# Expert layer of a two-layer diffusion backbone: GpSimd subtracts for the down weights, and the indirect additions of a pass are issued between chunks of the next

## Chip, cores, metric

One core of one Trainium2 chip runs the whole program. The metric is the device time in microseconds (us); lower is better.

## What is computed

The network has two layers over 1024 tokens of width 1024. Layer 0 is a mixer (windowed attention and gated MLP) with a dense SwiGLU; layer 1 is a pooling mixer with a mixture of experts, top 2 of 8. The change is in the mixture of experts:

```python
def _moe_swiglu(h, w_router, w_gate, w_up, w_down):
    ...
    order = jnp.argsort(flat_e)
    token_of = order // TOP_K
    xs = tok[token_of]
    group_sizes = jnp.bincount(flat_e, length=N_EXPERTS).astype(jnp.int32)
    g = lax.ragged_dot(xs, w_gate, group_sizes)
    u = lax.ragged_dot(xs, w_up, group_sizes)
    y = lax.ragged_dot(jax.nn.silu(g) * u, w_down, group_sizes)
    y = y * weights.reshape(-1)[order][:, None].astype(y.dtype)
    out = jax.ops.segment_sum(y, token_of, num_segments=n)
```

Gate and up weights of an expert are 1024 x 3584, its down weights 3584 x 1024, all fp32.

## The kernel before

`expert_mlp_phase` (L1657) serves both layers: with `table is None` as the dense MLP (prefix `ffn`), with a table as the experts (prefix `moe`). The routing phase ahead of it fills the table: up to 11 passes, each one expert and up to 512 of its tokens, padded to one of a few widths. This input makes nine passes that do work, of widths 128, 256, 352, 336, 128, 336, 144, 304 and 288, in this order.

A pass walks over 14 chunks (C) of 256 hidden columns. For each chunk SyncE loads 1 MB each of gate, up and down weights into double buffers (`raw_g`, `raw_u`, `raw_d`). The products are made as fp32r in parts: ScalarE rounds the raw weights to the upper part (`round_g`, `round_u`, `round_d`, all L2129), VectorE subtracts it from the raw weights to get the lower part (`rest_g`, `rest_u`, `rest_d`, all L2280), which lies in the place of the raw weights. TensorE multiplies upper by upper, upper by lower and lower by upper.

TensorE's order is hidden(0), hidden(1), down(0), hidden(2), down(1) and so on, at the end down(12), down(13), with the next pass's token rows transposed among the last products (`turn_rows`, L1956), then the result turned back (`turn_result`, L2029). `hidden` makes gate and up products into PSUM; ScalarE applies silu, VectorE multiplies (`whole`, L2316) and splits the hidden values; `down` makes eight blocks of the result in four PSUM banks, which VectorE adds to `y_t` (`add`, L2336).

There are three forms of a pass: wide (256 to 512 columns), narrow (144 or 160, where both halves of the tokens go through in one product and VectorE adds the halves, L2292), and a pass of few (128 tokens), where the weights are the moving operand (`hidden_few` L2034 with products at L2047 to L2049, `down_few` L2062 with L2080 to L2082) and the hidden values are turned by TensorE (`turn_few`, L2059). In a pass of few VectorE's order per chunk is `whole_few` (L2350), `rest_u` of c + 1, `rest_d` of c, `rest_few` (L2355), `rest_g` of c + 2. ScalarE's is silu, `round_d` of c, the rounding of the hidden values, `round_g` and `round_u` of c + 2. Each width has code of its own on TensorE, ScalarE and VectorE, to which the engine branches by the pass's width.

`down` and `down_few` wait for `d_split` (the lower part of the down weights is made) and `h_split` (the hidden values are split). `d_rounded` counts ScalarE's upper parts.

GpSimd does no arithmetic here, but tiny copies and indirect DMAs. In a pass p it waits until the result rows of p - 1 are stored, names the rows (`name_rows`: row numbers and weights of this pass, L2581 and L2583), fetches the token rows of pass p + 1 (`fetch`: four tiles, a copy at L2569 and an indirect DMA at L2572 each), and when the result tiles `y_out` are weighted by ScalarE and VectorE (`y_left`, `y_right`), it adds them to memory with four indirect accumulating DMAs, each waiting for the one before (`scatter_result`, L2587). The next phase starts when all are stored.

Of the kernel before, what the change touches and what calls it, by code (L numbers as in the profile page):

```python
# [36 lines left out]
KD = D // P  # L37
# [1619 lines left out]
def expert_mlp_phase(nc, name, shape, weights, columns, ident, rows_of, y_rows, table, aside=None, gate_row=None, results=None, y_out=None, last_stored=None, x_rows=None):  # L1657
# [19 lines left out]
    with ctx:  # L1677
# [206 lines left out]
        def _(pool):  # L1884
# [16 lines left out]

            def scatter_result(p):


                for t in range(TILES_PASS):
                    if t:
                        pool.wait_ge(y_stored[t - 1], p * 16 + 16 + S0)
                    pool.wait_ge(y_left, p * TILES_PASS + t + 1 + O0)
                    pool.wait_ge(y_right, p * TILES_PASS + t + 1 + O0)
                    pool.sem_inc(scattered, 1)  # L1910
                    results.add(pool, t, y_out[:, t, :]).then_inc(y_stored[t], 16)

            def one_pass(p):
                if table is not None:
                    for t in range(TILES_PASS):
                        pool.wait_ge(y_stored[t], p * 16 + S0)
                    results.name_rows(pool, p).then_inc(weighed, 1)
                    pool.wait_ge(weighed, p + 1)
                if has_next(p):
                    fetch(p + 1)  # L1920
                if aside and p == 0:
                    for to, rows in aside:
                        pool.dma_start(to, rows).then_inc(aside_ld, 16)
                if table is None:
                    add_result(p)
                else:
                    scatter_result(p)

            if table is not None:
# [3 lines left out]
                for t, rows in enumerate(results.spare_rows):  # L1933
                    pool.dma_start(rows, y_out[:, t, :]).then_inc(y_stored[t], 16)
            each_pass(pool, one_pass)
            if aside:
# [324 lines left out]
        def _(dve):  # L2261
# [26 lines left out]
            def rest_d(p, c, par):  # L2288
                rest(p * C + c, par, raw_d, d_hi, d_lo, d_rounded, d_split)
# [68 lines left out]
            def pass_of_few(p):  # L2358
                dve.sem_inc(halves_added, 2 * C * FB)

                def step(c, par, rest_next=True):
                    whole_few(p, c, par)
                    rest_u(p, c + 1, 1 - par)
                    rest_d(p, c, par)
                    rest_few(p, c, par)
                    if rest_next:
                        rest_g(p, c + 2, par)
# [18 lines left out]
            def one_pass(p, width, narrow):  # L2386
# [7 lines left out]
                def step(c, par, share=2, rest_next=True):  # L2394
# [25 lines left out]
                    if share:  # L2420
                        for db in range(2, 5):
                            add(p, c - 1, db, cols, share == 1)
                    rest_d(p, c, par)
                    if share:
# [196 lines left out]
```

## Time and profile before

| | us |
|---|---|
| median of 3 runs | 3980.71 (3975.57 to 3989.97) |
| profiled execution, its own time | 3975.54 |
| its span, first to last instruction | 3973.8 |
| TensorE busy in the span | 3619.2 (91%) |
| VectorE busy | 2265.7 (57%) |
| ScalarE busy | 1699.4 (43%) |
| GpSimd busy | 186.9 (5%) |

The expert passes lie between about 1585 and 3947 us of the span. The page's line by slices shows TensorE at nine tenths or more in nearly all of them; its mean granted clock over the span is 0.959 of full speed. In the tables PE is TensorE, PEld its weight loads, DVE VectorE, ACT ScalarE, POOL GpSimd and SP SyncE. A time in square brackets behind an instruction is how long the engine sat idle before it, and what ended that; "issue" is idle time in which it waited for nothing that the profile shows.

### The profile page before, as it was taken

How to read it: one execution, taken by the hardware profiler on the slowest of the kernel's cores; microseconds unless marked ns; L12 is line 12 of the kernel's file. 1: busy time of each engine (PE TensorE's matmuls, PEld its weight loads, DVE VectorE, ACT ScalarE, POOL GpSimd, SP SyncE). 2: the span in 40 equal slices, each digit the busy share in tenths (PEclk: the TensorE clock that was granted, in tenths of full speed). 3: DMA queues.
4: the chain of work that ended last, by engine and by line, in shares of the span. 5: the costliest groups of instructions: out<-in, count | busy, mean ns of one | idle time of the engine just before them, and what ended most of it. 6: DMA issues, size and time to landing. Idle time of an engine off the chain costs nothing. (4 is left out here: it accounts for less than half of the span.)

```text
span 3973.8 us, 61167 instructions
## 1 busy us (share of the span) xinstructions
PE 3619.2 (91%) x22552; PEld 3315.3 (83%) x22553; DVE 2265.7 (57%) x2990; ACT 1699.4 (43%) x1994; POOL 186.9 (5%) x195
## 2 busy tenths in 40 slices
PE   7988897999999964989999989989999999998994
PEld 4985556888888852989999989988899898998994
DVE  3518843444444464767655555557555697665664
ACT  4236624222322153755443343346543565444443
POOL 0000001000000001010010010000100101001000
PEclk8999998999999987999999999999999999999997
DMA  5115425222422143975453454359643566545544
GB/s 175 33 67 205 176 104 204 95 95 95 117 95 95 42 137 131 350 250 189 168 170 127 148 150 148 137 159 364 201 147 138 177 246 198 180 159 161 181 158 144
DMA packets 408781, 627.95 MB, mean 158 GB/s; under 512 B 17982, under 2 KB 331966, under 8 KB 408588
## 3 DMA queue, kind: packets, MB, share of 16 engines
q1 hardware_dynamic: 389820, 557.22, 40.4%
q0 software_dynamic: 18480, 67.38, 6.4%
q8 instruction: 88, 1.44, 0.1%
q10 hardware_dynamic: 288, 1.05, 0.1%
q14 instruction: 105, 0.86, 0.1%
HBM read 579.46 MB, written 46.15 MB: 157 GB/s over the span
## 5 line engine op out<-in xcount | busy, mean ns | idle before, releaser
L2280 DVE TENSOR_TENSOR moe_gu_lo<-moe_raw_gu_lo,moe_gu_hi 128x2048 fp32r<-128x2048 f32 x254 | 580.6, 2286 | 160.2 <-ACT moe_gu_hi L2129 155.5
L2129 ACT ACTIVATE moe_gu_hi<-moe_raw_gu_lo 128x2048 fp32r<-128x2048 f32 x254 | 485.9, 1914 | 272.1 <-DMA moe_raw_gu_lo<-in_moe_w_gate 227.4
L1969 PE MATMUL moe_g<-moe_x,moe_gu_hi 128*128 128x336 f32 (+4 forms) x1344 | 415.4, 309 | 32.9 <-issue 23.8
L2336 DVE SCALAR_TENSOR_TENSOR moe_y_t<-moe_y,moe_cols,moe_y_t 128x288 f32<-128x288 f32 (+4 forms) x728 | 372.7, 536 | 106.5 <-PE moe_y L1971 105.5
L1969 PE MATMUL moe_y<-moe_h,moe_d_hi 128*128 128x336 f32 (+4 forms) x1344 | 411.7, 306 | 4.0 <-DVE moe_y_t L2332 4.0
L1970 PE MATMUL moe_g<-moe_x,moe_gu_hi 128*128 128x336 f32 (+4 forms) x1344 | 415.0, 309 | 0.0
L1971 PE MATMUL moe_g<-moe_x,moe_gu_lo 128*128 128x336 f32 (+4 forms) x1344 | 413.8, 308 | 0.0
L1970 PE MATMUL moe_u<-moe_x,moe_gu_hi 128*128 128x336 f32 (+4 forms) x1344 | 410.4, 305 | 0.0
L1970 PE MATMUL moe_y<-moe_h,moe_d_hi 128*128 128x336 f32 (+4 forms) x1344 | 410.4, 305 | 0.0
L1971 PE MATMUL moe_y<-moe_h,moe_d_lo 128*128 128x336 f32 (+4 forms) x1344 | 409.7, 305 | 0.0
L1971 PE MATMUL moe_u<-moe_x,moe_gu_lo 128*128 128x336 f32 (+4 forms) x1344 | 409.6, 305 | 0.0
L1969 PE MATMUL moe_u<-moe_x,moe_gu_hi 128*128 128x336 f32 (+4 forms) x1344 | 409.5, 305 | 0.0
L2316 DVE TENSOR_TENSOR moe_h_full<-moe_h_full,moe_u 128x336 f32<-128x336 f32 (+4 forms) x168 | 80.4, 479 | 489.9 <-PE moe_u L1971 487.1
L2280 DVE TENSOR_TENSOR moe_d_lo<-moe_raw_d_lo,moe_d_hi 128x2048 fp32r<-128x2048 f32 x126 | 287.7, 2284 | 10.2 <-ACT moe_d_hi L2129 10.2
L1969 PEld LDWEIGHTS moe_g<-moe_x,moe_gu_hi 128*128 128x128 f32 x1344 | 257.7, 192 | 35.2 <-issue 35.2
L2161 ACT ACTIVATE moe_h<-moe_h_full 128x336 fp32r<-128x336 f32 (+5 forms) x196 | 87.0, 444 | 460.8 <-DVE moe_h_full L2316 460.7
L1970 PEld LDWEIGHTS moe_g<-moe_x,moe_gu_hi 128*128 128x128 f32 x1344 | 257.9, 192 | 0.0
L1971 PEld LDWEIGHTS moe_g<-moe_x,moe_gu_lo 128*128 128x128 f32 x1344 | 257.4, 192 | 0.0
L1969 PEld LDWEIGHTS moe_y<-moe_h,moe_d_hi 128*128 128x128 f32 x1344 | 253.3, 188 | 4.5 <-DVE moe_y_t L2332 4.5
L1970 PEld LDWEIGHTS moe_y<-moe_h,moe_d_hi 128*128 128x128 f32 x1344 | 253.4, 189 | 0.0
L1970 PEld LDWEIGHTS moe_u<-moe_x,moe_gu_hi 128*128 128x128 f32 x1344 | 253.4, 189 | 0.0
L1971 PEld LDWEIGHTS moe_u<-moe_x,moe_gu_lo 128*128 128x128 f32 x1344 | 253.3, 188 | 0.0
(368 smaller groups left out, 8098.7 us busy)
## 6 DMA issues: line engine op xcount, KB each, us to landing
moe_raw_gu_lo<-in_moe_w_gate SPq DMA_DIRECT2D x127, 1024.0 KB, 4.9
moe_raw_gu_lo<-in_moe_w_up SPq DMA_DIRECT2D x127, 1024.0 KB
moe_raw_d_lo<-in_moe_w_down SPq DMA_DIRECT2D x126, 1024.0 KB
att_w_mod<-in_w_ada SPq DMA_DIRECT2D x20, 2048.0 KB, 7.8
ffn_raw_gu_lo<-in_ffn_w_gate SPq DMA_DIRECT2D x22, 1024.0 KB, 5.5
ffn_raw_gu_lo<-in_ffn_w_up SPq DMA_DIRECT2D x22, 1024.0 KB
ffn_raw_d_lo<-in_ffn_w_down SPq DMA_DIRECT2D x22, 1024.0 KB
mod_w<-in_w_ada SPq DMA_DIRECT2D x4, 2048.0 KB, 10.6
```

What stands on the lines that cost most here:

```text
L1969: pe.matmul(bank[:, 0:width], wh, moving[:, 0, 0:width], start=start, stop=False)
L1970: pe.matmul(bank[:, 0:width], wh, moving[:, 1, 0:width], start=False, stop=False)
L1971: return pe.matmul(bank[:, 0:width], wl, moving[:, 0, 0:width], start=False, stop=stop)
L2129: act.activation(hi[par][:, :, :], raw[par][:, :, :], ACT.Copy).then_inc(rounded, 1)
L2161: act.activation(h[par][:, f, 0, 0:width], h_full[:, f, 0:width], ACT.Copy).then_inc(h_rounded, 1)
L2280: dve.tensor_tensor(lo[par][:, :, :], raw[par][:, :, :], hi[par][:, :, :].bitcast(F), ALU.subtract).then_inc(split, 1)
L2316: dve.tensor_tensor(h_full[:, f, 0:width], h_full[:, f, 0:width], up, ALU.mult)\
L2336: dve.scalar_tensor_tensor(y_t[:, db, 0:cols], y_ps[db % 4][:, 0:cols], gate, y_t[:, db, 0:cols], ALU.mult, ALU.add).then_inc(y_added, 1)
```

## The change

GpSimd makes the lower parts of the down weights in the expert passes (`lower_d`), in VectorE's place; the dense MLP keeps `rest_d` on VectorE. GpSimd's order in a pass becomes: chunk 0's lower part, scatter of tile 0 of pass p - 1, chunk 1's, tile 1, and so on to tile 3; chunk 4's; naming of the rows; then the lower parts of chunks 5 to 8 with the token rows of the next pass fetched tile by tile behind each; then chunks 9 to 13. Pass 0 has no scatter; the last pass that ran is scattered behind the loop.

```diff
--- before.py
+++ after.py
@@ -1899,32 +1899,49 @@
                     done = last_stored if p == passes - 1 else y_stored
                     pool.dma_start(y_rows(p, t), y_out[:, t, :], accum_op=ALU.add).then_inc(done[t], 16)
 
-            def scatter_result(p):
-
-
-                for t in range(TILES_PASS):
-                    if t:
-                        pool.wait_ge(y_stored[t - 1], p * 16 + 16 + S0)
-                    pool.wait_ge(y_left, p * TILES_PASS + t + 1 + O0)
-                    pool.wait_ge(y_right, p * TILES_PASS + t + 1 + O0)
-                    pool.sem_inc(scattered, 1)
-                    results.add(pool, t, y_out[:, t, :]).then_inc(y_stored[t], 16)
-
-            def one_pass(p):
-                if table is not None:
-                    for t in range(TILES_PASS):
-                        pool.wait_ge(y_stored[t], p * 16 + S0)
-                    results.name_rows(pool, p).then_inc(weighed, 1)
-                    pool.wait_ge(weighed, p + 1)
+            def scatter(p, t):
+
+
+                if t:
+                    pool.wait_ge(y_stored[t - 1], p * 16 + 16 + S0)
+                pool.wait_ge(y_left, p * TILES_PASS + t + 1 + O0)
+                pool.wait_ge(y_right, p * TILES_PASS + t + 1 + O0)
+                pool.sem_inc(scattered, 1)
+                results.add(pool, t, y_out[:, t, :]).then_inc(y_stored[t], 16)
+
+            def lower_d(p, c):
+
+                n, par = p * C + c, c % 2
+                pool.wait_ge(d_rounded, n + 1)
+                pool.tensor_tensor(d_lo[par][:, :, :], raw_d[par][:, :, :], d_hi[par][:, :, :].bitcast(F), ALU.subtract)\
+                    .then_inc(d_split, 1)
+
+            def dense_pass(p):
                 if has_next(p):
                     fetch(p + 1)
                 if aside and p == 0:
                     for to, rows in aside:
                         pool.dma_start(to, rows).then_inc(aside_ld, 16)
-                if table is None:
-                    add_result(p)
-                else:
-                    scatter_result(p)
+                add_result(p)
+
+            def expert_pass(p, first=False):
+
+
+                for t in range(TILES_PASS):
+                    lower_d(p, t)
+                    if not first:
+                        scatter(p - 1, t)
+                lower_d(p, TILES_PASS)
+                for t in range(TILES_PASS):
+                    pool.wait_ge(y_stored[t], p * 16 + S0)
+                results.name_rows(pool, p).then_inc(weighed, 1)
+                pool.wait_ge(weighed, p + 1)
+                pool.wait_ge(x_turned, p * KD + X0)
+                for t in range(TILES_PASS):
+                    lower_d(p, TILES_PASS + 1 + t)
+                    rows_of(pool, p + 1, t, x_rows[:, t, :]).then_inc(x_loaded, 16)
+                for c in range(2 * TILES_PASS + 1, C):
+                    lower_d(p, c)
 
             if table is not None:
                 fetch(0)
@@ -1932,7 +1949,18 @@
                 pool.wait_ge(scattered, 1)
                 for t, rows in enumerate(results.spare_rows):
                     pool.dma_start(rows, y_out[:, t, :]).then_inc(y_stored[t], 16)
-            each_pass(pool, one_pass)
+            if table is None:
+                each_pass(pool, dense_pass)
+            else:
+                expert_pass(0, True)
+                with pool.Fori(1, passes) as p:
+                    width_no = pool.value_load(table[0:1, 1, bass.ds(p, 1)], min_val=0, max_val=len(WIDTHS))
+                    with pool.If(width_no > 0):
+                        expert_pass(p)
+                        pool.nop()
+                ran = pool.value_load(table[0:1, 0, 15:16], min_val=1, max_val=passes)
+                for t in range(TILES_PASS):
+                    scatter(ran - 1, t)
             if aside:
                 pool.wait_ge(aside_ld, 16 * len(aside))
 
@@ -2361,7 +2389,6 @@
                 def step(c, par, rest_next=True):
                     whole_few(p, c, par)
                     rest_u(p, c + 1, 1 - par)
-                    rest_d(p, c, par)
                     rest_few(p, c, par)
                     if rest_next:
                         rest_g(p, c + 2, par)
@@ -2420,7 +2447,8 @@
                     if share:
                         for db in range(2, 5):
                             add(p, c - 1, db, cols, share == 1)
-                    rest_d(p, c, par)
+                    if table is None:
+                        rest_d(p, c, par)
                     if share:
                         for db in range(5, KD):
                             add(p, c - 1, db, cols, share == 1)
```

## Rows read from the trace of the kernel before

**Rows 1.** Busy time by stretch: a pass of 352, of few, narrow
```profile
core 0: us, PE busy (x) PEld busy (x) DVE busy (x) ACT busy (x) POOL busy (x), PEclk, DMA share, GB/s
2050.00:2290.00 240.00, 240.00 (x1502) 240.00 (x1502) 135.61 (x158) 88.29 (x81) 0.00 (x0) 1.00 0.41 142
1640.00:1700.00 60.00, 60.00 (x427) 56.20 (x426) 51.46 (x34) 43.02 (x35) 0.00 (x0) 1.00 1.00 361
3220.00:3262.00 42.00, 41.65 (x309) 40.95 (x308) 40.62 (x60) 25.95 (x26) 0.00 (x0) 1.00 0.69 246
```

**Rows 2.** The page's costliest groups: busy us, mean ns, idle before, releaser
```profile
L2280 DVE TENSOR_TENSOR moe_d_lo<-moe_raw_d_lo,moe_d_hi 128x2048 fp32r<-128x2048 f32 x126 | 287.7, 2284 | 10.2 <-ACT moe_d_hi L2129 10.2
```

**Rows 3.** Timeline of GpSimd and VectorE: start us, duration us
```profile
1568.81 3.52 POOL L1931 MEMSET moe_y_out<- 128x4096 f32 x1
...
3162.95 1.64 POOL L2581 COPY row_now<-token_of 128x4 int32 x1 [6.16 <-DMA scratch_x<-moe_y_out,row_now]
3162.26 2.29 DVE L2280 TENSOR_TENSOR moe_d_lo<-moe_raw_d_lo,moe_d_hi 128x2048 fp32r<-128x2048 f32 x1
...
3173.42 0.19 POOL L2569 COPY token_now<-token_of 128x1 int32 x1
3173.43 0.94 DVE L2336 SCALAR_TENSOR_TENSOR moe_y_t<-moe_y,moe_cols,moe_y_t 128x288 f32<-128x288 f32 x2
```

**Rows 4.** Timeline of ScalarE and VectorE in the pass of 352
```profile
2139.62 1.90 ACT L2129 ACTIVATE moe_d_hi<-moe_raw_d_lo 128x2048 fp32r<-128x2048 f32 x1
...
2147.73 2.28 DVE L2280 TENSOR_TENSOR moe_gu_lo<-moe_raw_gu_lo,moe_gu_hi 128x2048 fp32r<-128x2048 f32 x1
...
2162.66 1.90 ACT L2129 ACTIVATE moe_d_hi<-moe_raw_d_lo 128x2048 fp32r<-128x2048 f32 x1
```

**Rows 5.** Timeline of TensorE and ScalarE at the joints between passes
```profile
1731.23 0.58 PE L1969 MATMUL moe_g<-moe_x,moe_gu_hi 128*128 128x256 f32 x1 [4.80 <-DVE moe_x L2342]
...
1990.55 0.66 PE L1969 MATMUL moe_g<-moe_x,moe_gu_hi 128*128 128x352 f32 x1 [4.22 <-issue]
...
2333.07 0.64 PE L1969 MATMUL moe_g<-moe_x,moe_gu_hi 128*128 128x336 f32 x1 [9.89 <-issue]
2338.31 1.28 ACT L2129 ACT_TABLE_LOAD   x1 [14.80 <-issue]
...
2668.30 0.69 PE L2059 MATMUL moe_u<-ident,moe_h_full 128*128 128x128 f32 x2 [7.41 <-DVE moe_h_full L2350]
...
3143.70 0.39 PE L1967 MATMUL moe_g<-moe_x,moe_gu_hi 128*128 128x288 f32 x1 [2.90 <-DVE moe_gu_lo L2280]
...
3639.50 0.60 PE L1969 MATMUL moe_g<-moe_x,moe_gu_hi 128*128 128x288 f32 x1 [7.03 <-issue]
```

**Rows 6.** Timeline of the first pass of few, one chunk
```profile
1650.21 0.40 PE L2080 MATMUL moe_y<-moe_d_hi,moe_h 128*128 128x512 f32 x1
1658.93 0.40 PE L2080 MATMUL moe_y<-moe_d_hi,moe_h 128*128 128x512 f32 x1
...
1652.35 2.29 DVE L2280 TENSOR_TENSOR moe_gu_lo<-moe_raw_gu_lo,moe_gu_hi 128x2048 fp32r<-128x2048 f32 x1
...
1652.22 1.92 ACT L2129 ACTIVATE moe_d_hi<-moe_raw_d_lo 128x2048 fp32r<-128x2048 f32 x1 [0.32 <-DMA moe_raw_d_lo<-in_moe_w_down]
```

**Rows 7.** Timeline of the last chunk of the second pass of few
```profile
2792.98 2.28 DVE L2280 TENSOR_TENSOR moe_d_lo<-moe_raw_d_lo,moe_d_hi 128x2048 fp32r<-128x2048 f32 x1
...
2795.95 0.63 PE L1956 MATMUL moe_g<-ident,moe_x_rows 128*128 128x128 f32 x4 [3.92 <-DVE moe_h L2355]
```

**Rows 8.** GpSimd's first scatter of pass 2; DMA queues in 2326:2328, then 2328:2329
```profile
2322.77 1.61 POOL L2587 DMA_INDIRECT scratch_x<-moe_y_out,row_now  x1 [290.88 <-DVE moe_y_out L2451]
...
q0 software_dynamic: 97, 0.39, 102.7%
...
q14 instruction: 3, 0.02, 13.9%
q8 instruction: 1, 0.02, 5.9%
```

## Prediction, made before the changed kernel was run

> **What bounds the kernel now.** I read the busy shares by stretch first. In the expert phase (from about 1560 us to the end of the last scatter near 3947) TensorE is filled in every steady stretch: 240.00 of 240 us in a pass of 352 columns, 60.00 of 60 in a pass of 128 tokens (pass "of few"), 41.65 of 42 in the narrow pass of 144 [rows 1]. VectorE, which the change relieves, is at 57%, 86% and 97% there. The pass of few has a second limit at the same height: its DMA share is 1.00. So relieving VectorE gives nothing in a steady stretch. What idle time TensorE has lies at the joints between passes, where the reader should look at the gaps and at who ended them [rows 5].
>
> **What the change takes from VectorE.** 126 subtractions (9 passes of 14 chunks) of 2.284 us, 287.7 us in all [rows 2]. By rows 1 this is worth 0 while TensorE is full; the narrow pass has VectorE nearest to its limit, but TensorE waits for nothing there either.
>
> **What it gives to GpSimd: the price of one subtraction.** No row shows a GpSimd operation on two tensors. The nearest rows: VectorE does it in 2.28 us [rows 2], the lower end; GpSimd writes 4096 elements per partition in 3.52 us [rows 3], 0.86 ns each, so one pass over 2048 elements is 1.76 us. With two reads one after the other and the write beside them it is 3.5 us, with all three apart 5.3 us. I take the middle, 4.4 us; the ends stay in the range. The Trainium skill (GPSIMD Engine Reference, section Elementwise, side-by-side cycle accounting) gives 4497 ns for such an operation of 2048 fp32 elements; with it the price below would be 0.1 us a chunk higher.
>
> **Is it hidden?** In a wide pass d_hi is ready about 3 us after hidden(c) ends (2139.62 + 1.90), and down(c) comes only after down(c-1) and hidden(c+1), one chunk of 23 us (d_hi at 2139.62, the next at 2162.66) after hidden(c) [rows 4]. 4.4 or 5.3 us vanish in that. For the last chunk there is no hidden(c+1): there VectorE made d_lo behind five additions, ending when down(12) ends; GpSimd starts at once and ends at the same time, and 16 transposes stand in front of down(13). Cost 0.
>
> **Who else is held.** This is what decides. The trace shows that a GpSimd instruction that reads SBUF stands still while VectorE runs a subtraction with two SBUF inputs: a copy that takes 0.19 us took 1.64 us when it began at 3162.95 inside VectorE's d_lo of 3162.26 to 3164.55, and ended with it. A copy that ran beside an addition out of PSUM (3173.42) took its 0.19 us [rows 3]. So there is a lock for two-input work, and additions from PSUM stand outside it. No row shows the reverse, VectorE held behind GpSimd, as GpSimd's reads are all short; I assume that it holds both ways. The Trainium skill (SBUF, State Buffer, section Who interferes with whom) says so: whichever starts first keeps the shared read interface for the whole instruction and the other fully blocks. Its rule speaks against the change.
>
> In the wide passes the lock costs nothing: GpSimd would run from 2141.7 to 2146.1, when VectorE only adds from PSUM; the next gu_lo began at 2147.73 [rows 4]. In the narrow pass VectorE's next gu_lo would be held some 0.5 us in each chunk, against the 2.2 us that it no longer spends on d_lo: 14 x 0 to 0.5 us, I take +2.
>
> In the pass of few it costs. One chunk is 8.72 us (down begins on TensorE at 1650.21 and at 1658.93 [rows 6]). Locked work in a chunk: two gu_lo at 2.20 us from start to start and 4.4 us on GpSimd, with the gating (0.35 us) between the two gu_lo: 2 x 2.20 + 0.35 + 4.4 = 9.2 us, more than 8.72. With the upper price it is 10.1, with 3.5 us 8.3, no loss. On top comes the order: rest_u and the rounding of d by ScalarE end up within 0.5 us of each other (rest_u begins 1652.35, d_hi is ready at 1652.22 + 1.92 = 1654.14, so 1.8 us of room now; VectorE slips by some 1.3 to 1.5 us, as rest_g has to wait for GpSimd ahead of it); I estimate that GpSimd takes the lock first in every fourth chunk; then the u half of the next chunk is about 3 us late. I take 0.5 + 0.5 = 1.0 us a chunk, 26 steady chunks in two such passes (pass 0 and pass 4): +26 (0 with 3.5 us; 26 x 1.9 = 49 with 5.3 us). Nothing is hidden there, since TensorE is full.
>
> The last chunk of these passes: TensorE waits 3.92 us, to 2795.95, for h_lo behind d_lo [rows 7]. h_lo comes 2.2 us earlier now, d_lo (from 2792.98) is 4.4 instead of 2.2 us after rest_u, and down_few waits for both ahead of its transposes: +1.5 us each, +3.
>
> **What moves: the scatters.** Now the four indirect additions of a pass are issued one behind the other right at the joint, the first of pass 2 at 2322.77 [rows 8]. The code of the next pass's width has to be fetched at the same moment: after the last transposes of pass 2 TensorE waits 9.89 us for "issue" (nothing but its next instruction), ScalarE 14.80 us [rows 5]. Between 2326 and 2328 only the scatter's queue moves packets, at 102.7% of the engines, and in the us after it three packets of instruction queue 14 and one of queue 8 come at once [rows 8]. The fetches stood behind the scatter. At the joint before 1990.55 the wait was 4.22 us [rows 5]; I take that as the price of the fetch when the scatter catches little of it. The change issues scatter t after d_lo of chunk t, so the first one comes about 20 us after the joint. What it gives back:
> - joint at 2333: 9.89 to 4.2, 5.7 us; at 3639: 7.03 to 4.2, 2.8 us;
> - joint at 2653: TensorE waits 7.41 us for VectorE's gating, behind ScalarE that came late by code; 5 us of it;
> - joint at 3130: 2.90 us for gu_lo, same cause, 3 us;
> - the smaller ones (1990, 3343, the first chunks at 1760 and 3160) 3 to 4 us together. The joints after the two passes of few wait for moe_x (4.80 us at 1731.23) and not for code, and give 0.
> Sum -20; below, if other loads also take their time, -8; above, with the first chunks' stalls gone, -30.
> What is late next is the fetch itself, 4.2 us.
>
> **What else GpSimd's queue now holds back.** The scatters wait behind lower_d(t), the naming of rows behind lower_d(4), the fetch of the next pass's tokens behind lower_d(5) to (8). Who waits for them: y_out is next written at the pass's end, and the rows are turned before the last down. 14 chunks of 8.7 us or more leave room: 0. In the pass of few each row fetch adds a copy that stands behind gu_lo (2.0 us), 0.8 us and an issue of 1.0 us in front of the next d_lo, and all four scatters now fall into the stretch where the DMA share is 1.00, while two of them used to lie at its joint: +4 together (0 to +8). The last pass's four scatters stay where they are, with nothing in front: 0. The dense phase keeps VectorE's d_lo: 0.
>
> **Sum.** 0 - 20 + 26 + 3 + 2 + 4 = +15, less 2 for the waits at the start of a pass of few that the added ones overlap: +13. The profiled execution took 3975.5 us (span 3973.8), so 3988.5; the median of the runs shown is 5.2 us above it, so I forecast 3993 us. What a measurement of this kernel can tell from no change is about 0.3%, 12 us; the sum stands at that border.
>
> **Rivals.**
> 1. VectorE isn't held by GpSimd, or hardly. For it: only the other direction is shown. Against: a lock has two sides. Then the passes of few lose nothing (GpSimd would end at 4.4 us after d_hi, just ahead of down) and the joints remain: 3980.7 - 20 + 3 = 3963. Chance 0.2.
> 2. GpSimd takes the lock ahead of rest_u in every second chunk of the passes of few. Price: the u half 3.1 us late in half of the chunks, 26 x (1.55 + 0.6) = 56 instead of 26 us: 4023, slower than before. It decides where ScalarE's d_hi is ready before VectorE is through with the gating; by the numbers above they come within 0.5 us. Chance 0.15.
> 3. The joints give nothing: the scatters, 20 us later, stand in front of the code of the chunk loop that is then fetched, or the fetches take 7 to 10 us by themselves. For it: a fetch queues behind a scatter wherever the scatter lies; against: a fetch inside a pass runs ahead of a TensorE that is full, with work queued for it. 3993 + 20 = 4013. Chance 0.15.
> 4. The additions from PSUM are held too (they read y_t from SBUF). Then down stalls once its four banks are full, 2 us in each of 98 chunks: +200, 4190. The copy at 3173.42 speaks against it. Chance 0.05.
> That the scatters don't move, or GpSimd doesn't do the work, can't be.
> My forecast's own case (3975 to 4010) has 0.45.
>
> **From these to the numbers.** Range 3957 to 4026: it leaves out rival 4, the far part of rival 2 and the tail of rival 1. Faster than 3969: most of rival 1 and a little of the forecast's case, 0.21; within 0.3%: 0.27; slower than 3993: half of the forecast's case and rivals 2 to 4, 0.52.
>
> **What would show each step.** GpSimd's d_lo near 4.4 us where VectorE adds; in the passes of few gu_lo durations or gaps that grow to 4 us beside it, the chunk at 9.7 instead of 8.72 us and TensorE waiting for d_lo or gu_lo; TensorE's "issue" waits at 2333 and 3639 down to about 4 us with no queue 0 packets there; wide passes unchanged in length. I am wrong if TensorE shows gaps inside wide passes (rival 4), if the chunk of few stays at 8.7 (rival 1), or if the joints stay at 7 to 10 us (rival 3).

## The result, and the profile after

The changed kernel takes 4003.98 us in the median (4001.38 to 4009.64) against 3980.71 (3975.57 to 3989.97): a ratio of 1.0057 [1.0045, 1.0069], about 23 us slower. The profiled execution took 4001.38 us with a span of 3999.6, against 3975.5 and 3973.8 before: 25.8 us more span to explain. Before's profiled execution is the fastest of its runs (5 us below the median) and that of the changed kernel the fastest of its own (3 us below), so a few us of difference between two profiles are within what runs vary by.

The page after: busy us of each engine, then the groups of the two subtractions (busy us, mean ns, idle before, releaser). The last line is the second of these groups on the page before.

```profile
PE 3626.1 (91%) x22552; PEld 3316.1 (83%) x22553; DVE 2092.5 (52%) x2864; ACT 1702.4 (43%) x1994; POOL 869.3 (22%) x321
...
L1916 POOL TENSOR_TENSOR moe_d_lo<-moe_raw_d_lo,moe_d_hi 128x2048 fp32r<-128x2048 f32 x126 | 598.7, 4752 | 1490.6 <-ACT moe_d_hi L2157 1490.4
L2308 DVE TENSOR_TENSOR moe_gu_lo<-moe_raw_gu_lo,moe_gu_hi 128x2048 fp32r<-128x2048 f32 x254 | 657.7, 2589 | 208.0 <-ACT moe_gu_hi L2157 207.0
...
L2280 DVE TENSOR_TENSOR moe_gu_lo<-moe_raw_gu_lo,moe_gu_hi 128x2048 fp32r<-128x2048 f32 x254 | 580.6, 2286 | 160.2 <-ACT moe_gu_hi L2129 155.5
```

VectorE gave up 126 operations and 287.7 us [rows 2], yet is busy only 173.2 us less. 77.1 of the missing us stand in the second group: the 254 subtractions for gate and up, which the change doesn't touch, grew from 580.6 us (2286 ns each) to 657.7 (2589 ns). They stood still beside GpSimd, the direction that no row of before could show.

Busy time by stretch, as [rows 1]: the first pass of few, the narrow pass, and the same 240 us of a pass of 352.

```profile
core 0: us, PE busy (x) PEld busy (x) DVE busy (x) ACT busy (x) POOL busy (x), PEclk, DMA share, GB/s
1590.00:1727.00 137.00, 126.23 (x855) 115.62 (x854) 100.33 (x56) 91.88 (x72) 92.28 (x24) 0.98 0.91 329
3180.00:3330.00 150.00, 141.57 (x1024) 139.22 (x1025) 120.04 (x195) 86.84 (x85) 73.81 (x24) 0.98 0.75 247
2050.00:2290.00 240.00, 240.00 (x1502) 240.00 (x1502) 113.85 (x145) 86.90 (x82) 62.22 (x22) 1.00 0.44 145
```

The wide pass is as full as before, with 62 us of GpSimd beside it at no cost. The other two have holes in TensorE now. From the first product of hidden(0) of a pass to the same in the next:

| stretch | before | after | difference |
|---|---|---|---|
| pass 0, few | 142.9 | 154.4 | +11.5 |
| pass 4, few | 155.0 | 165.3 | +10.3 |
| pass 6, narrow | 213.0 | 222.1 | +9.1 |
| passes 1, 2, 3, 5, 7, 8, each with the joint behind it | 1816.5 | 1810.1 | -6.4 |
| begin of the phase and tail | | | +1.3 |

What TensorE waited for in the phase (engine and line, released by: us in all, times, longest), first a line of before, then those of after:

```profile
PE moe_g L1969 <- issue: 23.8, 4, 9.9
...
PE moe_g L1997 <- issue: 20.9, 4, 8.6
...
PE moe_g L1984 <- POOL moe_d_lo L1916: 14.8, 3, 6.3
...
PE moe_y L2108 <- POOL moe_d_lo L1916: 10.9, 12, 1.2
...
PE moe_y L1995 <- DVE moe_y_t L2364: 7.9, 11, 1.2
```

The last three groups are new or much longer (the last was 2.6 us with a longest of 1.0 before); the wait for instructions at the joints fell only from 23.8 to 20.9 us.

One chunk and a half of the first pass of few, timeline of GpSimd, VectorE and one wait of TensorE (start us, duration us, [idle before <- releaser]):

```profile
1655.93 2.56 POOL L2600 DMA_INDIRECT moe_x_rows<-scratch_xn,token_now  x1 [0.81 <-POOL token_now L2597]
...
1658.51 4.61 POOL L1916 TENSOR_TENSOR moe_d_lo<-moe_raw_d_lo,moe_d_hi 128x2048 fp32r<-128x2048 f32 x1
...
1660.03 5.25 DVE L2308 TENSOR_TENSOR moe_gu_lo<-moe_raw_gu_lo,moe_gu_hi 128x2048 fp32r<-128x2048 f32 x1 [2.09 <-ACT moe_gu_hi L2157]
...
1663.07 2.26 POOL L2597 COPY token_now<-token_of 128x1 int32<-128x1 int32 x1
...
1663.18 0.50 PE L2108 MATMUL moe_y<-moe_d_hi,moe_h 128*128 128x512 f32 x1 [1.11 <-POOL moe_d_lo L1916]
...
1665.54 2.28 DVE L2308 TENSOR_TENSOR moe_gu_lo<-moe_raw_gu_lo,moe_gu_hi 128x2048 fp32r<-128x2048 f32 x1
...
1666.12 2.57 POOL L2600 DMA_INDIRECT moe_x_rows<-scratch_xn,token_now  x1 [0.80 <-POOL token_now L2597]
...
1668.71 4.62 POOL L1916 TENSOR_TENSOR moe_d_lo<-moe_raw_d_lo,moe_d_hi 128x2048 fp32r<-128x2048 f32 x1
```

GpSimd's subtraction takes 4.61 us. The gate half's gu_lo, released inside it at 1660.03, ends 5.25 us later, which is 2.2 us behind GpSimd's end at 1663.12: it was held for all of the rest. Then GpSimd is held in turn: a copy of one column takes 2.26 us and an issue 2.57, both beside a gu_lo. So from subtraction to subtraction GpSimd needs 1668.71 - 1658.51 = 10.20 us, and that is the length of the chunk. Down chunk to down chunk TensorE took 8.73 to 9.83 us in the first five intervals of pass 0, 10.11, 10.29, 10.08 and 10.27 where a row fetch lies between, 9.25, 9.27 and 9.08 after these, and 13.64 for the last one with the transposes behind it (before: 8.71 to 8.83 after a first one of 9.43, and 10.81).

The narrow pass, VectorE and GpSimd over one chunk:

```profile
3238.89 2.63 DVE L2364 SCALAR_TENSOR_TENSOR moe_y_t<-moe_y,moe_cols,moe_y_t 128x288 f32<-128x288 f32 x6
...
3240.12 4.63 POOL L1916 TENSOR_TENSOR moe_d_lo<-moe_raw_d_lo,moe_d_hi 128x2048 fp32r<-128x2048 f32 x1 [6.49 <-ACT moe_d_hi L2157]
...
3242.96 0.46 DVE L2320 TENSOR_REDUCE moe_h_full<-moe_g 128x144 f32<-128x288 f32 x1 [1.43 <-PE moe_g L1996]
3243.33 3.57 DVE L2308 TENSOR_TENSOR moe_gu_lo<-moe_raw_gu_lo,moe_gu_hi 128x2048 fp32r<-128x2048 f32 x1
...
3251.65 0.94 DVE L2364 SCALAR_TENSOR_TENSOR moe_y_t<-moe_y,moe_cols,moe_y_t 128x288 f32<-128x288 f32 x2
...
3252.22 0.40 PE L1995 MATMUL moe_y<-moe_h,moe_d_hi 128*128 128x288 f32 x1 [0.77 <-DVE moe_y_t L2364]
```

Six additions out of PSUM ran in 2.63 us with GpSimd's subtraction beside them, and GpSimd lost nothing either: they stand outside the lock. The gu_lo of 3243.33 was held 1.3 us. From the reduction at 3242.96 to the additions that free down's banks at 3251.65 there are 8.69 us.

The joint ahead of pass 3, as [rows 5], and the DMA queues in its last ten us (2334:2344; packets, MB, share of the 16 engines):

```profile
2343.11 0.64 PE L1997 MATMUL moe_g<-moe_x,moe_gu_hi 128*128 128x336 f32 x1 [8.57 <-issue]
...
2344.53 1.28 ACT L2157 ACT_TABLE_LOAD   x1 [9.66 <-issue]
```

```profile
q8 instruction: 4, 0.07, 2.8%
q14 instruction: 8, 0.07, 2.3%
```

The scatter is gone from here: twelve packets of instructions and nothing else in ten us. ScalarE's wait fell from 14.80 to 9.66 us, TensorE's only from 9.89 to 8.57.

### The profile page after: what moved, and what is told of

Read it like the earlier page. It is cut to its first block and busy times, and to the rows that moved or that the text cites. A ratio compares the mean times of both kernels' runs of the same rounds, so it can differ in the third digit from the quotient of the medians.

```text
span 3999.6 us, 61216 instructions
## 1 busy us (share of the span) xinstructions
PE 3626.1 (91%) x22552; PEld 3316.1 (83%) x22553; DVE 2092.5 (52%) x2864; ACT 1702.4 (43%) x1994; POOL 869.3 (22%) x321
## 3 DMA queue, kind: packets, MB, share of 16 engines
q8 instruction: 87, 1.43, 0.1%
## 5 line engine op out<-in xcount | busy, mean ns | idle before, releaser
L1916 POOL TENSOR_TENSOR moe_d_lo<-moe_raw_d_lo,moe_d_hi 128x2048 fp32r<-128x2048 f32 x126 | 598.7, 4752 | 1490.6 <-ACT moe_d_hi L2157 1490.4
L2308 DVE TENSOR_TENSOR moe_gu_lo<-moe_raw_gu_lo,moe_gu_hi 128x2048 fp32r<-128x2048 f32 x254 | 657.7, 2589 | 208.0 <-ACT moe_gu_hi L2157 207.0
L2364 DVE SCALAR_TENSOR_TENSOR moe_y_t<-moe_y,moe_cols,moe_y_t 128x288 f32<-128x288 f32 (+4 forms) x728 | 385.5, 538 | 175.8 <-PE moe_y L1999 174.0
L1997 PE MATMUL moe_g<-moe_x,moe_gu_hi 128*128 128x336 f32 (+4 forms) x1344 | 415.3, 309 | 28.5 <-issue 20.9
L1998 PEld LDWEIGHTS moe_u<-moe_x,moe_gu_hi 128*128 128x128 f32 x1344 | 253.3, 188 | 0.0
L1997 PEld LDWEIGHTS moe_u<-moe_x,moe_gu_hi 128*128 128x128 f32 x1344 | 253.2, 188 | 0.0
```

The lines of the kernel that those rows point to most:

```text
L1916: pool.tensor_tensor(d_lo[par][:, :, :], raw_d[par][:, :, :], d_hi[par][:, :, :].bitcast(F), ALU.subtract)\
L1997: pe.matmul(bank[:, 0:width], wh, moving[:, 0, 0:width], start=start, stop=False)
L1998: pe.matmul(bank[:, 0:width], wh, moving[:, 1, 0:width], start=False, stop=False)
L2308: dve.tensor_tensor(lo[par][:, :, :], raw[par][:, :, :], hi[par][:, :, :].bitcast(F), ALU.subtract).then_inc(split, 1)
L2364: dve.scalar_tensor_tensor(y_t[:, db, 0:cols], y_ps[db % 4][:, 0:cols], gate, y_t[:, db, 0:cols], ALU.mult, ALU.add).then_inc(y_added, 1)
```

## The experiments

Diffs are against the changed kernel. Where a sum of intervals is given, it is that of the thirteen from one down chunk of a pass of few to the next, the end transposes included.

**1. The move alone.** VectorE makes d_lo again, the scatters stay between the chunks.

```diff
                 pool.wait_ge(d_rounded, n + 1)
-                pool.tensor_tensor(d_lo[par][:, :, :], raw_d[par][:, :, :], d_hi[par][:, :, :].bitcast(F), ALU.subtract)\
-                    .then_inc(d_split, 1)
...
                     rest_u(p, c + 1, 1 - par)
+                    rest_d(p, c, par)
                     rest_few(p, c, par)
...
-                    if table is None:
-                        rest_d(p, c, par)
+                    rest_d(p, c, par)
```

> VectorE makes the lower parts of the down weights again; the scatters, the naming of the rows and the fetches of token rows stay where the change put them (GpSimd still waits for d_rounded as a clock). My theory: the loss is all the subtraction on GpSimd, the move alone is a small gain at the joints: 3972 us (-9), chunks of few at 8.7 us also where rows are fetched. Rival: the gain of 6 us in the wide passes comes from VectorE's relief, and the move does nothing or costs (scatters beside a full DMA): 3981 to 3985 us.

Measured: 3971.69 us, ratio 0.9973 [0.9963, 0.9984], span 3969.5, as expected. This is the lowest median of the study. Its groups of the two subtractions, and TensorE's wait at the joints:

```profile
L2306 DVE TENSOR_TENSOR moe_gu_lo<-moe_raw_gu_lo,moe_gu_hi 128x2048 fp32r<-128x2048 f32 x254 | 580.5, 2286 | 129.2 <-ACT moe_gu_hi L2155 128.7
...
L2306 DVE TENSOR_TENSOR moe_d_lo<-moe_raw_d_lo,moe_d_hi 128x2048 fp32r<-128x2048 f32 x126 | 287.7, 2284 | 14.5 <-ACT moe_d_hi L2155 14.5
...
PE moe_g L1995 <- issue: 22.1, 4, 8.7
```

gu_lo is back at 2286 ns, so GpSimd's subtraction was what held it, and the 77 us are gone. All that the change loses it loses by the subtraction; the move gives a little, 9 us between the medians of before and of this run, 11 us by the ratio. The joints keep 22.1 us of waits for instructions.

**2. As long, but with nothing to read.** GpSimd fills d_lo with zeros, 2048 + 2048 + 1024 elements, in place of subtracting.

```diff
-                pool.tensor_tensor(d_lo[par][:, :, :], raw_d[par][:, :, :], d_hi[par][:, :, :].bitcast(F), ALU.subtract)\
-                    .then_inc(d_split, 1)
...
+                pool.memset(d_lo[par][:, :, :].bitcast(F), 0.0).then_inc(d_zeroed, 1)
...
+                pool.memset(d_lo[par][:, :, :].bitcast(F), 0.0).then_inc(d_zeroed, 1)
...
+                pool.memset(d_lo[par][:, :, 0:D // 2].bitcast(F), 0.0).then_inc(d_split, 1)
```

> In place of the subtraction GpSimd fills the lower part with zeros by three fills of 2048, 2048 and 1024 elements (about 4.4 to 4.7 us, as long as the subtraction, with no read of SBUF); the lower parts of the down weights are left out of the computation. Lock theory (VectorE's two-input work is held by GpSimd's reads): gu_lo goes back to 2.29 us, chunks of few without a row fetch from 9.2 to 8.72 us, the narrow pass 9 us shorter: about 3986 us. Rival (only the later d_lo, 4.6 us, counts): nothing changes, 4003 us.

Measured: 3993.2 us, ratio 1.0021 [1.001, 1.0032], span 3983.6. Its rows: VectorE's group, and one chunk's work of GpSimd in pass 0.

```profile
L2316 DVE TENSOR_TENSOR moe_gu_lo<-moe_raw_gu_lo,moe_gu_hi 128x2048 fp32r<-128x2048 f32 x254 | 581.1, 2288 | 227.4 <-ACT moe_gu_hi L2165 225.1 <-issue 0.7
...
1675.86 1.80 POOL L1919 MEMSET moe_d_lo<- 128x2048 f32 x1 [2.83 <-ACT moe_d_hi L2165]
...
1677.82 1.81 POOL L1922 MEMSET moe_d_lo<- 128x2048 f32 x1 [0.15 <-POOL moe_d_lo L1919]
...
1679.79 0.95 POOL L1925 MEMSET moe_d_lo<- 128x1024 f32 x1 [0.15 <-POOL moe_d_lo L1922]
...
1680.79 0.50 PE L2116 MATMUL moe_y<-moe_d_hi,moe_h 128*128 128x512 f32 x1 [0.39 <-POOL moe_d_lo L1925]
```

4.9 us of GpSimd without reads hold no gu_lo: it stays at 2288 ns. But the kernel is still slower than before, between the two expectations. By the ratios to before (0.9973, 1.0021, 1.0057) the change is worth -11 us by the move, +19 by the length of GpSimd's work and +14 by its reads. By spans the loss splits into -4.3 us for the move (3973.8 to 3969.5), +14.1 for the length of GpSimd's work (to 3983.6) and +16.0 for its reads (to 3999.6); run 2's seven runs lie between 3983.86 and 3997.46 us and its profiled one 7.6 us below their median, so the split is rough.

By place, the last 16.0 are 7.4 us in the narrow pass (214.7 to 222.1), 3.2 at the joint ahead of pass 3 (5.39 to 8.57; a wait that differs between builds, see the open points), but only 4.2 in pass 0 (sum 123.9 to 128.2) and nothing in pass 4 (135.5 to 135.2). The length costs 5.8 and 9.8 in these two passes (118.2 to 123.9, 125.8 to 135.5). So in the passes of few most of the loss is there without a single read: TensorE waits 8.2 us for d_lo, up to 2.3 at a time. The chunks of pass 0's first half run at 8.73 to 8.99 us here and at 9.09 to 9.27 with the reads, except the second interval (10.19 here, 9.83 there); behind the fetches there is no such difference (9.39, 9.47, 8.82 against 9.25, 9.27, 9.08).

The division between length and lock isn't settled by this run, though. In [rows 6] d_hi was ready at 1654.14 and the next down began at 1658.93, 4.79 us later. The three fills take 4.88 us and overrun that room; a subtraction that nobody holds takes 4.61 and would just fit. Nor is the lock wholly gone: a copy of GpSimd's, 0.19 us when free, still took 0.82 us at 1651.91. No run has 4.6 us of GpSimd without reads.

**3. Half on each engine.** GpSimd subtracts one half of d_lo, VectorE the other in its old place.

```diff
-                pool.tensor_tensor(d_lo[par][:, :, :], raw_d[par][:, :, :], d_hi[par][:, :, :].bitcast(F), ALU.subtract)\
+                pool.tensor_tensor(d_lo[par][:, 0, :], raw_d[par][:, 0, :], d_hi[par][:, 0, :].bitcast(F), ALU.subtract)\
...
+            def rest_half_d(p, c, par):
+                dve.wait_ge(d_rounded, p * C + c + 1)
+                dve.tensor_tensor(d_lo[par][:, 1, :], raw_d[par][:, 1, :], d_hi[par][:, 1, :].bitcast(F), ALU.subtract)\
+                    .then_inc(d_halved, 1)
```

> GpSimd subtracts one half (1024 elements) of each lower part of the down weights, VectorE the other. By the sum of locked work a chunk of few needs 2 x 2.20 + 0.35 + 1.1 + 2.35 = 8.2 us, less than TensorE's 8.7, and GpSimd's own queue with a row fetch 2.35 + 2.27 + 0.8 + 2.55 = 8.0 us: all chunks at 8.72 us, the narrow pass as before the change, 3974 us. Rival (any GpSimd read beside VectorE's costs its full length or more, or the order of the lock rules): chunks stay above 9 us, 3990 us or more.

Measured: 3981.43 us, ratio 0.9992 [0.9982, 1.0001], span 3987.4 (the profiled execution was the slowest of ten): no difference from before that can be told, and neither the expected 3974 us nor the rival's 3990. Timeline of one pair of halves:

```profile
1677.57 2.69 POOL L1917 TENSOR_TENSOR moe_d_lo<-moe_raw_d_lo,moe_d_hi 128x1024 fp32r<-128x1024 f32 x1 [2.01 <-ACT moe_d_hi L2162]
...
1677.92 3.43 DVE L2326 TENSOR_TENSOR moe_d_lo<-moe_raw_d_lo,moe_d_hi 128x1024 fp32r<-128x1024 f32 x1
```

Both halves are released by the same rounding, and VectorE's, where the whole took 2.28 us, took 3.43 us behind GpSimd's. Chunks of pass 0 without a fetch are at 8.72 to 8.81 us again, with one of 9.14. The narrow pass stays long (219.5). Sharing an operation between two engines that take one lock makes it a queue.

**4. One copy for four.** The token numbers of a whole pass are copied at once, so three of the four held copies are gone from GpSimd's queue.

```diff
-            pool.tensor_copy(keep["token_now"][:, t:t + 1], keep["token_of"][:, bass.ds(p * TILES_PASS + t, 1)]).then_inc(picked, 1)
-            pool.wait_ge(picked, p * TILES_PASS + t + 1)
+            if t == 0:
+                pool.tensor_copy(keep["token_now"][:, :], keep["token_of"][:, bass.ds(p * TILES_PASS, TILES_PASS)]).then_inc(picked, 1)
+                pool.wait_ge(picked, p + 1)
```

> The changed kernel with one copy of all four columns of token numbers ahead of the first row fetch, in place of a copy ahead of each. If GpSimd's own queue (copy 2.27 + 0.8 + issue 2.55 + subtraction 4.63 = 10.25 us) makes the chunks with a row fetch 10.2 us long in the passes of few, three of four of them fall to 9.2 us: 6 chunks x 1.0 us, 3998 us. Rival (the DMA traffic of the rows makes them long): no change, 4004 us.

Measured: 4006.72 us, ratio 1.006 [1.0045, 1.0075], span 4005.6: no gain over the changed kernel, where 3998 us was expected. The four intervals with a fetch in pass 0 became 10.13, 9.29, 9.66 and 12.87, where they were 10.11, 10.29, 10.08 and 10.27. The second and third fell by 1.0 and 0.4 us, as GpSimd's shorter queue says, but the last one grew by 2.6. In that last one TensorE waits for VectorE's gating, and ahead of it ScalarE waits for weights to arrive:

```profile
1682.74 1.91 ACT L2157 ACTIVATE moe_gu_hi<-moe_raw_gu_lo 128x2048 fp32r<-128x2048 f32 x1 [2.15 <-DMA moe_raw_gu_lo<-in_moe_w_up]
...
1685.50 0.44 PE L2087 MATMUL moe_u<-ident,moe_h_full 128*128 128x128 f32 x2 [1.83 <-DVE moe_h_full L2378]
```

So the loads are late there, on DMA engines that are busy at 0.99 in 1640:1690. That the token rows, which move through the same engines, make them late is likely but not shown.

**5. The scatters back towards the joint.** Two of the four ahead of chunk 0, two behind its subtraction.

```diff
-                for t in range(TILES_PASS):
-                    lower_d(p, t)
-                    if not first:
+                if not first:
+                    for t in range(2):
                         scatter(p - 1, t)
-                lower_d(p, TILES_PASS)
+                lower_d(p, 0)
+                if not first:
+                    for t in range(2, TILES_PASS):
+                        scatter(p - 1, t)
+                for t in range(1, TILES_PASS + 1):
+                    lower_d(p, t)
```

> GpSimd subtracts as in the changed kernel, but the scatters of tiles 0 and 1 are issued ahead of chunk 0's lower part again, those of tiles 2 and 3 right behind it. If the scatters at the joint are what costs 4 to 7 us there, as the step from the changed kernel to one with the move alone suggests, this is 4009 us (+5). Rival (the joints' waits are the fetch alone, whatever lies beside it): 4004 us.

Measured: 4017.49 us, ratio 1.0088 [1.0073, 1.0102], span 4015.3, 8 us beyond the expectation. Begin of pass 4, GpSimd's queue and TensorE's first down:

```profile
2688.99 3.43 POOL L2619 DMA_INDIRECT scratch_x<-moe_y_out,row_now  x1 [0.16 <-issue]
...
2702.21 1.56 POOL L2619 DMA_INDIRECT scratch_x<-moe_y_out,row_now  x1 [9.79 <-DMA scratch_x<-moe_y_out,row_now]
...
2703.21 9.60 POOL L1916 TENSOR_TENSOR moe_d_lo<-moe_raw_d_lo,moe_d_hi 128x2048 fp32r<-128x2048 f32 x2
...
2708.45 0.79 PE L2112 MATMUL moe_y<-moe_d_hi,moe_h 128*128 128x512 f32 x1 [8.76 <-POOL moe_d_lo L1916]
```

A scatter waits 9.79 us for the one before it to land, and the subtraction of chunk 1 stands behind that wait; the interval was 17.65 us. TensorE's wait ahead of pass 3 was 7.81 us (8.57 in the changed kernel), ahead of pass 8 it was 7.32 (5.15) and ahead of pass 6 it was 7.73 (2.12). So the scatters at the joint cost nothing at the first of these and several us at the other two, though the wait ahead of pass 6 also reached 5.3 to 5.4 us in runs 4, 7 and 8 without them. The 8.76 us aren't all net loss: from the first product of pass 4 to that of pass 5 it is 169.4 us against 165.3. Once GpSimd makes something that TensorE needs, two scatters in a row hold that up.

**6. GpSimd subtracts in wide passes only.** In the passes of few and the narrow one VectorE does it.

```diff
-            def lower_d(p, c):
+            def lower_d(p, c, mine):
...
+                if mine:
+                    pool.tensor_tensor(d_lo[par][:, :, :], raw_d[par][:, :, :], d_hi[par][:, :, :].bitcast(F), ALU.subtract)\
+                        .then_inc(d_split, 1)
...
-                    if table is None:
+                    if table is None or narrow:
                         rest_d(p, c, par)
```

> GpSimd subtracts in the wide passes alone, VectorE in the passes of few and the narrow one; the rest as in the changed kernel. If VectorE's relief is worth nothing where TensorE is full, this equals the kernel with the move alone, 3972 us. Rival (relief helps the wide passes' joints by 1 us each): 3965 us. If GpSimd's reads hold VectorE up in wide passes too: above 3976 us.

Measured: 3974.77 us, ratio 0.9979 [0.997, 0.9988], span 3972.8. GpSimd's group:

```profile
L1917 POOL TENSOR_TENSOR moe_d_lo<-moe_raw_d_lo,moe_d_hi 128x2048 fp32r<-128x2048 f32 x84 | 389.2, 4633 | 1409.3 <-ACT moe_d_hi L2168 1409.3
```

84 subtractions moved, 192 us taken from VectorE, and the result can't be told from that of the move alone (0.9973 [0.9963, 0.9984]). Relief of VectorE is worth nothing there that these runs can tell, and GpSimd's reads cost nothing there. The narrow pass is at 212.1.

**7. The lock by itself.** VectorE does all its own work as in run 1; besides, GpSimd subtracts a constant tile from itself into a spare one that nobody waits for.

```diff
-                pool.tensor_tensor(d_lo[par][:, :, :], raw_d[par][:, :, :], d_hi[par][:, :, :].bitcast(F), ALU.subtract)\
-                    .then_inc(d_split, 1)
+                whole_ident = ident[:, :].unsqueeze(1).to_broadcast([P, 16, P])
+                pool.tensor_tensor(spare_out[:, :, :], whole_ident, whole_ident, ALU.subtract).then_inc(spared, 1)
```

> The kernel with the move alone, in which VectorE makes all lower parts, and GpSimd in addition subtracts two SBUF inputs of 2048 elements into a spare tile whenever d_hi is ready; nobody waits for that result. Lock theory: in a pass of few three of VectorE's subtractions and one of GpSimd's follow one another, 3 x 2.20 + 0.35 + 4.6 = 11.6 us a chunk instead of 8.72; the narrow pass gains 2 to 4 us a chunk; wide passes stay; about 4095 us, with VectorE's d_lo at 4 us or more where GpSimd works. Rival (only the lateness of d_lo counts): 3972 us and all of VectorE's at 2.29 us.

Measured: 4055.53 us in one execution, span 4053.8. Its three groups of two-input work:

```profile
L2312 DVE TENSOR_TENSOR moe_gu_lo<-moe_raw_gu_lo,moe_gu_hi 128x2048 fp32r<-128x2048 f32 x254 | 622.9, 2452 | 103.2 <-ACT moe_gu_hi L2161 103.1
...
L2312 DVE TENSOR_TENSOR moe_d_lo<-moe_raw_d_lo,moe_d_hi 128x2048 fp32r<-128x2048 f32 x126 | 502.1, 3985 | 9.4 <-ACT moe_d_hi L2161 9.4
...
L1921 POOL TENSOR_TENSOR moe_spare_out<-ident 128x2048 f32<-128x2048 f32 x126 | 503.1, 3993 | 1607.9 <-ACT moe_d_hi L2161 1607.9
```

TensorE waits for no result of this subtraction, and still the kernel is 84 us longer than run 1 by span: that is the lock, with what GpSimd's longer queue delays behind it. VectorE's d_lo grew from 2284 to 3985 ns. The expected 4095 us was too much by 40; it took the subtraction at 4.6 us, and of one tile from itself it takes 3.4 to 3.6. The intervals of pass 0, but for the last, are 10.2 to 10.8 us; locked work in a chunk is 3 x 2.20 + 0.35 + 3.5 (GpSimd, alone) = 10.45. The narrow pass grew to 244.6 us; pass 7, a wide one, took 295.4, as before (296.1).

**8. Half the length, half the reads.** GpSimd subtracts one half and fills the other with zeros.

```diff
-                pool.tensor_tensor(d_lo[par][:, :, :], raw_d[par][:, :, :], d_hi[par][:, :, :].bitcast(F), ALU.subtract)\
...
+                pool.memset(d_lo[par][:, 1, :].bitcast(F), 0.0).then_inc(d_zeroed, 1)
+                pool.wait_ge(d_zeroed, n + 1)
+                pool.tensor_tensor(d_lo[par][:, 0, :], raw_d[par][:, 0, :], d_hi[par][:, 0, :].bitcast(F), ALU.subtract)\
```

> The changed kernel, but GpSimd subtracts only half of each lower part (1024 elements, about 2.35 us of reading) and fills the other half with zeros first (0.95 us, no reading), so that half of the lower parts of the down weights is left out; VectorE makes none of them. By the sum of locked work a chunk of few needs 2 x 2.20 + 0.35 + 2.4 = 7.2 us, under TensorE's 8.72: chunks without a row fetch or a scatter at 8.72 us, the narrow pass within 2 us of its length before, 3974 us in all. Rival (any late d_lo on GpSimd costs, whatever its length, or the kernel with halves on both engines was slowed by something else than their collision on one release): 3981 us or more.

Measured: 3979.91 us, ratio 0.9993 [0.9984, 1.0003], span 3976.3; the total lies nearer to the rival's 3981 us than to the expected 3974, while the chunks and the narrow pass came as expected. GpSimd's two groups:

```profile
L1921 POOL TENSOR_TENSOR moe_d_lo<-moe_raw_d_lo,moe_d_hi 128x1024 fp32r<-128x1024 f32 x126 | 303.2, 2407 | 10.3
...
L1919 POOL MEMSET moe_d_lo<- 128x1024 f32 x126 | 120.0, 952 | 1697.7 <-ACT moe_d_hi L2162 1697.7
```

With 3.4 us in place of 4.75 the chunks of few without a fetch or a scatter are at 8.71 to 8.77 us but for two near 9.0, the narrow pass is at 211.2. Locked work in a chunk is then 2 x 2.20 + 0.35 + 2.4 = 7.2 us, below the 8.72 that TensorE needs. Of the 6.8 us of span that it has more than run 1, 4.6 lie in pass 4 (sum 130.4 against 125.8), in the chunks with scatters (intervals of 13.52, 9.16, 10.62 and 13.21, where run 1 has 8.79, 13.07, 8.73 and 10.72).

## Why the prediction was right, and where not

The forecast was 3993 us, slower by some 12; it came out slower by 23, inside the range. The direction was right, and the lock is there as it was read. But the mechanism was not complete: one cost was put at nothing (a late d_lo), and two terms were far off (the joints, the narrow pass). Its terms:

- **VectorE's relief, 0; wide passes, 0; last chunk of wide, 0.** Right within what the runs can tell. The wide window is full [rows 1 against after], and run 6 moved 84 subtractions without gain or loss.
- **GpSimd's subtraction at 4.4 us (3.5 to 5.3).** Measured mostly 4.60 to 4.63 alone, 4.75 in the mean with its own waits for the lock. The figure of 4497 ns that the Trainium skill has for it (GPSIMD Engine Reference, section Elementwise, side-by-side cycle accounting) is within 3% of the trace.
- **The lock holds both ways, and additions from PSUM stand outside.** Right, and shown: gu_lo +77 us, gone in runs 1 and 2, back in run 7. By the rule of the Trainium skill (SBUF, State Buffer, section Who interferes with whom) the one that starts first keeps the interface; the 5.25 us of 1660.03 agree. Rivals 1 and 4 fall.
- **A late d_lo, 0.** This was in the words of rival 1: without the lock the passes of few lose nothing, as GpSimd would end just ahead of down. Run 2 has no lock on gu_lo, and they lose 5.8 and 9.8 us over run 1. Its GpSimd work is 0.3 us longer than the subtraction, so for the subtraction itself the size stays open; but the 0.2 us of room that it leaves (4.61 of 4.79) is no margin, and the prediction gave it no cost.
- **Pass of few, 9.2 us of locked work in a chunk.** Right in size for the chunks without a fetch: 9.09 to 9.27, with a few longer. But "GpSimd takes the lock first in every fourth chunk" didn't happen, and rival 2 with it: from the first subtraction of each of the two passes on, the up half's gu_lo took 2.28 or 2.29 us every time, and it is the gate half's that was held, to between 2.73 and 5.55 us but for one of 2.31. In the chunks from 1675 to 1706 the up half had begun 0.8 to 2.2 us before d_hi was ready (1685.91 against 1684.81 + 1.92 = 1686.73), so GpSimd was never there first.
- **What else GpSimd's queue holds back, +4.** Under-sized in kind. I counted a held copy of 2.0, 0.8 and an issue of 1.0 us; the issue is held too, 2.56 us beside a gu_lo. 2.27 + 0.80 + 2.56 + 4.62 = 10.25 us is GpSimd's own period, and the chunks with a fetch have it. The errors nearly cancel, and that is luck: for the passes of few, their begins included, the terms were 26 + 3 + 4 - 2 - 5 = +26, the trace has +21.8.
- **The last chunk of few, +1.5 each.** Mis-sized: TensorE waits 6.23 and 6.25 us in place of 3.92 [rows 7], and the interval grew by 2.8 and 3.3. In pass 0 GpSimd's last subtraction was itself held (5.89 us from 1724.52), and the products behind a longer wait run at a lower clock (below).
- **The narrow pass, +2.** This term failed: with 3 us for its gu_lo at the begin the sum had -1 us there, the trace has +9.1. I took the 2.2 us that VectorE no longer spends as room for the held 0.5. They lie at another place. d_lo stood where VectorE now waits 1.43 us for TensorE's next gate (3242.96); the held gu_lo stands behind that point, in the chain from the reduction of that gate to the additions that free down's banks. Run 1 has that chain without the lock:

```profile
3232.35 0.45 DVE L2318 TENSOR_REDUCE moe_h_full<-moe_g 128x144 f32<-128x288 f32 x1
...
3239.62 0.94 DVE L2362 SCALAR_TENSOR_TENSOR moe_y_t<-moe_y,moe_cols,moe_y_t 128x288 f32<-128x288 f32 x2
```

  7.27 us there, 8.69 in the changed kernel, and TensorE pays 0.5 to 1.2 us in eleven chunks. Without the reads (run 2: 214.7) or with half of them (run 8: 211.2) it is nearly or wholly gone.
- **The joints, -20.** This step failed, and with the narrow pass it is the largest miss: "the fetches stood behind the scatter", 9.89 down to 4.2 us. The scatter did leave, and 8.57 us stayed. Outside the passes of few and the narrow one I had 5.7 + 2.8 and some 3.5, -12; the trace has -6.4. Ahead of pass 8 it held half (7.03 to 5.15). In pass 4 the 7.41 us for VectorE's gating stayed (7.38). Run 1, the move by itself, gains 9 to 11 us over before, about half of the 20. Rival 3 named it: the fetches take most of that time by themselves. I had read one coincidence (packets of the scatter, then packets of instructions) as a cause, with the joint of 4.22 us as the price of every fetch, though it is the price of another code at another joint.

So the subtraction on GpSimd makes the loss (run 1), but the sign doesn't need the lock: with fills that read nothing, 0.3 us longer than the subtraction, the kernel was already 0.2% slower than before (run 2). The reads add some 14 to 16 us, about half of them in the narrow pass. Against the forecast by terms, the trace has 6 us less from the joints, 10 more in the narrow pass, and 4 back in the passes of few.

**What stays open.** How the loss in the passes of few divides between a late d_lo and the lock, as said at run 2. The wait ahead of pass 3 was 8.3 to 8.9 us in the changed kernel and runs 1, 4, 6 and 8, and 5.1 to 5.4 in runs 2, 3 and 7, with the scatters out of the way in all of these; I don't know what decides it and haven't tried. The move alone gives 0.27% by the comparison (11 us) where the two profiled executions differ by 4.3 us of span. The one of before was its fastest, 5 us below its median; what makes before vary by 14 us from run to run, and run 1 by 8, the traces don't tell.

## What to carry to other kernels

Before work goes from VectorE to GpSimd, add up per loop all that reads two tensors from SBUF on either engine, with GpSimd's at twice the length (4.61 against 2.28 us here), and compare with the period. Also ask when the result is needed: 4.61 us into a room of 4.79 is no slack. In the wide passes, where the sum was smaller than the period and a full chunk of slack lay behind it, the move was free and worth nothing, as VectorE was not the bound. Then read every instruction of GpSimd's queue at its held length, not the free one, and look for the chain that the held operation sits in, since room in front of that chain doesn't help it. Indirect DMAs that wait for each other, issued one at a time between other work, gave 0.3% here (run 1); two in a row ahead of work that TensorE needs cost 9.79 us of GpSimd's time (run 5).

## What the runs showed that I had not expected

- An issue of an indirect DMA on GpSimd is held by VectorE's two-input work as a copy is: 0.98 us free (run 2), 2.56 when it begins inside a gu_lo. One that had begun just before a gu_lo took its 0.98 to 1.01 us (run 7). The mean over the 40 row fetches went from 1396 to 1866 ns.
- GpSimd's subtraction of a tile from itself took 3.4 to 3.6 us alone, that of two tensors 4.6. Filling costs 0.88 ns an element (1.81 us for 2048), so the write isn't what sets either.
- After the waits of 6.23 and 6.25 us at the ends of the two passes of few TensorE's granted clock was 0.50 for the next 4 us (1.2 of 2.4 GHz); after the 3.92 us of before it was 0.55 over 3.5 us in pass 0 and 0.61 over 4 us in pass 4. From the first transpose to the next down it took 4.15 us both times, before 3.76 and 3.29 [rows 7]. A stall at a joint is paid a second time in slow products behind it, already before the change, and a little more after it.
